# First expert's chunks issued in the routing's program, one set of raw tiles for three stages, splits ahead of biases, rounds tested by a register

### What is the reference?

```python
def reference(x, p, positions, ...):
    h = x
    h = h + hybrid_mixer(rms_norm(h, g_attn[0]), ...)
    h = h + moe(rms_norm(h, g_moe[0]), w_router[0], b_router[0], w_e1[0], b_e1[0], w_e2[0], b_e2[0])
    gate = sigmoid(rms_norm(h, g_ple[0]) @ w_ple_gate[0])
    h = h + gate * (p[0, 0] @ w_ple_proj[0])
    return rms_norm(h, g_final)

def moe(xn, ...):
    top_vals, top_idx = top_k(xn @ w_router + b_router, 4)
    gates = softmax(top_vals)
    # for each token t and each of its four experts e:
    #   u = xn[t] @ w1[e] + b1[e];  glu = min(u[::2], 7);  lin = clip(u[1::2], -7, 7)
    #   out[t] += gate * ((glu * sigmoid(1.702 * glu) * (lin + 1)) @ w2[e] + b2[e])
```

### What was edited?

The six raw tiles of the experts are allocated once for the whole kernel, and the mixer's probabilities and values, as well as the finish's raw gate rows and some of its h tiles, are views of them. SyncE issues the first four chunks of the first expert at the end of the mixer's program, as soon as the table is written; in the expert loop it issues chunks 4 to 11 of a round and then chunks 0 to 3 of the next, after the last round as well. Before the loop, ScalarE and VectorE split chunks ahead of the bias steps. Each engine loads the number of rounds once and tests a round by `passes - p > 0`. The one-block body stands ahead of the two-block body in the code. In the finish, two h tiles are loaded first, the gate matrix comes in four loads of 1 MB instead of eight of 512 KB, and the first gate split waits for all four.

```diff
@@ -65,6 +65,20 @@
 
 
     eng.sem_inc(sem("settled"), 1)
+
+
+EARLY = 4
+
+
+def load_chunk(sp, dram, e, to, c):
+
+    kh, w, g1, g2 = KD // 2, D // 2, 4, 2
+    if c < 2 * g1:
+        of, half, n = dram["w_e1"], c % 2, c // 2
+    else:
+        of, half, n = dram["w_e2"], (c - 2 * g1) // g2, (c - 2 * g1) % g2
+    return sp.dma_start(to[:, :, :], of[0].rearrange("e (k p) n -> p e k n", p=P)
+                        [:, ds(e, 1), half * kh:(half + 1) * kh, n * w:(n + 1) * w].rearrange("p e k n -> p (e k) n"))
 
 
 def phase_mixer(nc, dram, g, sem):
...
@@ -114,15 +128,16 @@
         half_sin = sb("half_sin", [P, HALF])
         qT = [sb(f"qT{j}", [P, T]) for j in range(2)]
         kT = [sb(f"kT{j}", [P, T]) for j in range(2)]
-        v = [sb(f"v{j}", [P, NT, P]) for j in range(2)]
-        prob = [[sb(f"prob{b}{m}", [P, T]) for m in range(2)] for b in range(2)]
-        probT = [[sb(f"probT{b}{m}", [P, NT, P]) for m in range(2)] for b in range(2)]
+        shared = [chunk[:, :, :].rearrange("p k w -> p (k w)")[:, m * T:(m + 1) * T] for chunk in g["raw"] for m in range(2)]
+        prob = [[shared[2 * b + m] for m in range(2)] for b in range(2)]
+        probT = [[shared[4 + 2 * b + m].rearrange("p (a t) -> p a t", t=P) for m in range(2)] for b in range(2)]
+        v = [shared[8 + j].rearrange("p (a t) -> p a t", t=P) for j in range(2)]
         stat = sb("stat", [P, 4, 2, 5])
         o_ss = sb("o_ss", [P, 4])
         o_row = [sb(f"o_row{j}", [P, P]) for j in range(2)]
         o_sq = [sb(f"o_sq{j}", [P, P]) for j in range(2)]
         mix = [sb(f"mix{j}", [P, T]) for j in range(2)]
-        negc = [[sb(f"negc0{m}", [P, T]) for m in range(2)], [sin, cos]]
+        negc = [shared[10:12], [sin, cos]]
         zeros = sb("zeros", [P, D // 4])
         zero_rows = sb("zero_rows", [P, (E_ * T + 2 * P) // P], I32)
         w_r = sb("w_r", [P, KD, E_])
...
@@ -345,6 +360,11 @@
                 if t < 5:
                     clear_rows(18 + t)
             sp.wait_ge(s("cleared"), 16 * 23)
+            sp.wait_ge(s("o"), NG)
+            sp.wait_ge(s("table"), 1)
+            e = sp.value_load(g["table"][0:1, 0:1], min_val=0, max_val=E_ - 1)
+            for c in range(EARLY):
+                load_chunk(sp, dram, e, g["raw"][c], c).then_inc(s("first_chunks"), 16)
 
         @block.scalar
         def _(act):
...
@@ -1128,7 +1148,7 @@
             share(NT - 1)
             dve.wait_ge(s("tabled"), 1)
             own.step(nc.vector.tensor_copy(g["table"][:, 0:3 * NPASS], proj[0:1, 0:3 * NPASS]))
-            own.step(nc.vector.tensor_copy(g["table"][:, 3 * NPASS:], pass_end[0:1, E_ - 1:E_]))
+            nc.vector.tensor_copy(g["table"][:, 3 * NPASS:], pass_end[0:1, E_ - 1:E_]).then_inc(s("table"), 1)
 
 
 def phase_experts(nc, dram, g, sem, free):
...
@@ -1153,7 +1173,7 @@
-        raw = [sb(f"raw{c}", [P, KH, W]) for c in range(RAW)]
+        raw = g["raw"]
...
@@ -1204,23 +1228,23 @@
             for part_ in range(2):
                 sp.dma_start(y[part_ * E_:(part_ + 1) * E_, :, :].rearrange("p b d -> p (b d)"), dram["b_e1"][0]
                              ).then_inc(s("b1"), 16)
-            w1 = dram["w_e1"][0].rearrange("e (k p) n -> p e k n", p=P)
-            w2 = dram["w_e2"][0].rearrange("e (k p) n -> p e k n", p=P)
+            sp.wait_ge(sem("m_first_chunks"), 16 * EARLY)
+            for c in range(EARLY):
+                sp.sem_inc(s(f"w{c}"), 16)
+            passes = total(sp)
             with sp.Fori(0, NPASS - 1) as p:
-                with sp.If(rows_left(sp, p) > 0):
-                    e = expert(sp, p)
-                    for c in range(C):
-
-                        split_done(sp, p - (c < RAW), (c - RAW) % C)
+                with sp.If(passes - p > 0):
+                    e, e_next = expert(sp, p), expert(sp, p + 1)
+                    for c in range(EARLY, C + EARLY):
+                        ahead, c = divmod(c, C)
+                        split_done(sp, p + ahead - (c < RAW), (c - RAW) % C)
                         if (c - RAW) % C >= C - G2:
-                            done(sp, p - 1, c - RAW + C)
-                        if c < 2 * G1:
-                            src, half, n = w1, c % 2, c // 2
-                        else:
-                            src, half, n = w2, (c - 2 * G1) // G2, (c - 2 * G1) % G2
-                        sp.dma_start(raw[c % RAW][:, :, :],
-                                     src[:, ds(e, 1), half * KH:(half + 1) * KH, n * W:(n + 1) * W].rearrange("p e k n -> p (e k) n")
-                                     ).then_inc(s(f"w{c}"), 16)
+                            done(sp, p + ahead - 1, c - RAW + C)
+                        load_chunk(sp, dram, e_next if ahead else e, raw[c % RAW], c).then_inc(s(f"w{c}"), 16)
+            sp.wait_ge(s("done"), C * passes + C)
+            for c in range(EARLY):
+                sp.wait_ge(s(f"w{c}"), 16 * passes + 16)
+            settle(sp, s)
 
         @block.tensor
         def _(pe):
...
@@ -1337,8 +1361,8 @@
             pe.wait_ge(s("padded"), 5)
             for b in range(PB):
                 turn(0, b)
+            passes = total(pe)
             with pe.Fori(0, NPASS - 1) as p:
-                rows = rows_left(pe, p)
 
                 def body_one():
                     pe.wait_ge(s("xT"), PB * p + 2)
...
@@ -1370,11 +1394,11 @@
                     down(p, 3, 2)
                     pe.sem_inc(s("act_turned"), G1)
 
-                with pe.If(rows > 0):
-                    with pe.If(rows > P):
+                with pe.If(passes - p > 0):
+                    with pe.If(rows_left(pe, p) <= P):
+                        body_one()
+                    with pe.Else():
                         body_two()
-                    with pe.Else():
-                        body_one()
 
         @block.scalar
         def _(act):
...
@@ -1392,23 +1416,23 @@
                 act.wait_ge(s("x_turned"), PB * n + PB + b + 1)
                 nc.scalar.activation(xT[:, :, 0, b * P:b * P + m], turned[:, :, 0:m], ACT.Copy).then_inc(s("xT_hi"), 1)
 
+            high(0, 0)
+            high(0, 1)
             act.wait_ge(s("b1_whole"), 1)
             nc.scalar.activation(b1[0:2 * E_, :].rearrange("p (b d) -> p b d", b=2), y[0:2 * E_, :, :], ACT.Copy
                                  ).then_inc(s("b1_hi"), 1)
+            high(0, 2)
+            high(0, 3)
             act.wait_ge(s("b1_turned"), 1)
             nc.scalar.activation(b1_cols[:, :, :, :], b1_ps[:, :, :, :], ACT.Copy).then_inc(s("b1_cols"), 1)
 
             act.wait_ge(s("b1_split"), 1)
             act.wait_ge(s("b1_cols"), 1)
             act.sem_inc(s("y_free"), G2)
-            for c in range(2):
-                high(0, c)
             for b in range(PB):
                 high_x(0, b)
-            for c in range(2, AHEAD + 1):
-                high(0, c)
+            passes = total(act)
             with act.Fori(0, NPASS - 1) as p:
-                rows = rows_left(act, p)
 
                 def y_out(blocks, c):
                     done(act, p, 2 * G1 + G2 + c)
...
@@ -1512,12 +1537,17 @@
-            n = act.value_load(table[0:1, 3 * NPASS:3 * NPASS + 1], min_val=1, max_val=NPASS)
-            act.wait_ge(s("y_out"), 32 * n + 32)
+            act.wait_ge(s("y_out"), 32 * passes + 32)
...
+            low(0, 0)
+            dve.wait_ge(s("b1"), 32)
+            nc.vector.tensor_scalar(y[0:2 * E_, :, 1::2], y[0:2 * E_, :, 1::2], 1.0, None, ALU.add).then_inc(s("b1_whole"), 1)
+            low(0, 1)
+            dve.wait_ge(s("b1_hi"), 1)
+            dve.wait_ge(s("b1_whole"), 1)
+            nc.vector.tensor_tensor(b1[E_:2 * E_, :].rearrange("p (b d) -> p b d", b=2), y[E_:2 * E_, :, :],
+                                    b1[E_:2 * E_, :].rearrange("p (b d) -> p b d", b=2).bitcast(F32), ALU.subtract
+                                    ).then_inc(s("b1_split"), 1)
+            low(0, 2)
+            dve.wait_ge(s("b1_cols"), 1)
+
...
+            select(0)
+            for b in range(PB):
+                low_x(0, b)
             own = Steps(dve, s("y_row"))
...
-            select(0)
-            for c in range(2):
-                low(0, c)
-            for b in range(PB):
-                low_x(0, b)
-            low(0, 2)
+            passes = total(dve)
...
@@ -1666,9 +1690,10 @@
                     if not last:
                         low(p + 1, 2)
 
-                with dve.If(rows > 0):
+                with dve.If(passes - p > 0):
+                    rows = rows_left(dve, p)
                     rows_next = rows_left(dve, p + 1)
-                    for big in (True, False):
+                    for big in (False, True):
                         with (dve.If(rows > P) if big else dve.If(rows <= P)):
                             if big:
                                 body_two()
...
@@ -1701,9 +1726,11 @@
             pool.wait_ge(sem("m_scattered"), 16 * NT * TOPK)
             fetch_numbers(start)
             gather(0)
```

(87 more changed lines are left out.)

### What does the profiler show before the change?

The page is one execution under the profiler, slowest core; times in us unless marked ns, Lnnn a source line. Parts: engine busy times, 40 slices in busy tenths (PEclk is TensorE's granted clock), DMA queues, the critical chain, the costliest instruction groups (busy, mean ns, idle before and its releaser), DMA issues. The chain is left out here.

```text
span 2644.9 us, 38932 instructions
## 1 busy us (share of the span) xinstructions
PE 2448.1 (93%) x12202; PEld 1975.2 (75%) x12203; DVE 1685.6 (64%) x2611; ACT 1373.4 (52%) x1843; POOL 290.5 (11%) x359
## 2 busy tenths in 40 slices
PE   6899999998974999999999999999999999999498
PEld 5566677776863777878887878789788997987266
DVE  6466553344355787766777776876667667667186
ACT  3344444444213666655656655665556555556242
POOL 1111111000141000000000000000000000000144
PEclk9899999998976999999999999999999999999699
DMA  4054424315736999876969876966869666669453
GB/s 124 9 181 144 143 97 144 136 42 188 183 66 236 320 368 348 300 259 217 345 232 353 302 262 216 363 239 218 314 212 325 219 218 247 214 218 337 164 207 128
DMA packets 329641, 584.35 MB, mean 221 GB/s; under 512 B 17528, under 2 KB 106104, under 8 KB 329504
## 3 DMA queue, kind: packets, MB, share of 16 engines
q1 hardware_dynamic: 304000, 502.33, 54.6%
q0 software_dynamic: 16192, 47.11, 5.7%
q10 hardware_dynamic: 9376, 33.95, 3.8%
HBM read 496.79 MB, written 86.56 MB: 221 GB/s over the span
## 5 line engine op out<-in xcount | busy, mean ns | idle before, releaser
L1566 DVE TENSOR_TENSOR e_lo<-e_raw,e_hi 128x2048 fp32r<-128x2048 f32 x346 | 790.5, 2286 | 180.4 <-ACT e_hi L1388 180.2
L1388 ACT ACTIVATE e_hi<-e_raw 128x2048 fp32r<-128x2048 f32 x346 | 658.8, 1912 | 182.2 <-PE e_prod L1326 90.9
L1286 PE MATMUL e_prod<-e_xT,e_hi 128*128 128x448 f32 x1456 | 486.0, 385 | 1.8 <-ACT e_y L1415 1.7
L1288 PE MATMUL e_prod<-e_xT,e_lo 128*128 128x224 f32 x1664 | 410.5, 267 | 0.0
L1264 PE MATMUL e_prod<-e_hi,e_xT 128*128 128x512 f32 x1216 | 398.3, 399 | 3.0 <-issue 3.0
L1288 PEld LDWEIGHTS e_prod<-e_xT,e_lo 128*128 128x128 f32 x1664 | 326.3, 196 | 6.1 <-issue 2.1
L1286 PEld LDWEIGHTS e_prod<-e_xT,e_hi 128*128 128x128 f32 x1456 | 283.3, 195 | 21.6 <-ACT e_y L1415 5.0
L1264 PEld LDWEIGHTS e_prod<-e_hi,e_xT 128*128 128x128 f32 x1216 | 231.4, 190 | 55.3 <-issue 2.2
L1264 PE MATMUL e_prod<-e_lo,e_xT 128*128 128x512 f32 x608 | 242.7, 399 | 0.0
L1326 PE MATMUL e_prod<-e_hi,e_act_hi 128*128 128x512 f32 x568 | 229.6, 404 | 0.0
L1326 PE MATMUL e_prod<-e_hi,e_act_lo 128*128 128x512 f32 x568 | 224.0, 394 | 0.0
(11 more groups left out here) (334 smaller groups left out, 3854.4 us busy)
## 6 DMA issues: line engine op xcount, KB each, us to landing
e_raw<-in_w_e_dram SPq DMA_DIRECT2D x384, 1024.0 KB, 9.8
scratch_y<-m_zeros SPq DMA_DIRECT2D x23, 2048.0 KB, 10.5
scratch_y<-e_y ACTq DMA_DIRECT2D x32, 512.0 KB, 8.2
m_w_raw<-in_w_in_dram SPq DMA_DIRECT2D x24, 512.0 KB, 4.4
scratch_y<-e_y ACTq DMA_DIRECT2D x13, 384.0 KB, 9.6
m_prob<-in_x_dram SPq DMA_DIRECT2D x8, 512.0 KB, 4.0
m_w_raw<-in_w_out_dram SPq DMA_DIRECT2D x8, 512.0 KB, 4.5
m_kT<-in_x_dram SPq DMA_DIRECT2D x8, 512.0 KB, 5.7
```

What stands on the lines that cost most here:

```text
L1286: nc.tensor.matmul(out[:, :, 0:BR], w_hi[:, k, cols], xT[:, kk, :, :], start=kk == 0, stop=False)
L1288: ins = nc.tensor.matmul(out[:, 1, 0:BR], w_lo[:, k, cols], xT[:, kk, 0, :], start=False, stop=False)
L1388: nc.scalar.activation(hi[c % (AHEAD + 1)][:, :, :], raw[c % RAW][:, :, :], ACT.Copy).then_inc(s("hi"), 1)
L1566: nc.vector.tensor_tensor(lo[slot][:, :, :], raw[c % RAW][:, :, :], hi[slot][:, :, :].bitcast(F32), ALU.subtract).then_inc(s("lo"), 1)
```

### What were the times without the change?

| | us |
|---|---|
| median of 3 runs | 2648.87 (2646.36 to 2652.43) |
| profiled execution, own time | 2646.54 |
| profiled execution, span | 2644.9 |
| TensorE matmul busy | 2448.1 (93%) |
| VectorE busy | 1685.6 (64%) |
| ScalarE busy | 1373.4 (52%) |
| mean granted TensorE clock | 0.965 |

### Did it help?

Change in run time: -0.59%.

The kernel after takes 2631.89 us (median of 5 runs, 2630.40 to 2637.14) against 2648.87 us before. The ratio is 0.9941 with a 95% interval of 0.9925 to 0.9956, so it is faster by about 16 us, and 2641 us had been forecast. The experiments ran on three other chips, where the kernel before took 2637.61 to 2639.74 us. Compare ratios there, not times. The whole change was not run on those chips, so a difference between its 0.9941 and the ratio of an experiment holds only as far as ratios carry over from chip to chip. Where two experiments shared a chip, their difference is given as well.

What follows compares the result with a forecast made beforehand. TensorE was taken to set the time inside the expert rounds, so the change could act only at three seams: -5 - 9 + 7 = -7 us, giving 2641 us, with 2627 to 2655 us in 8 of 10 cases.

Steps and rivals of the forecast that it cites:

- this seam: Experts' last store to the finish, 23 us with 18 empty rounds: the register test drops loads, not jumps, gaining 9 us.
- The mis-sized term: Empty rounds at the experts' end: about 1 us each, 18 us in all, of which the register test saves half.
- the experts' start: Before the first expert matmul: early chunks and splits put first gain 5 us; TensorE's 6.02 us loop entry stays.
- The finish: First gate split waits for all four loads, landing some 31 us in: 9 us late, 2 us back, 7 us lost.
- the three seams: Experts' start, experts' end and finish: the only places the change can act, because TensorE stands idle there.
- The way to a slower kernel: Experts' end is barrier and jumps, SyncE's late loads delay the first barrier, finish pays 7 us: 2655 us; slower 0.20.

### Why the prediction came out as it did

**The main cause of the gain is two edits of the expert loop, the register test and the order of TensorE's two bodies; the finish takes part of it back.** The kernel is 0.9941 (0.9925 to 0.9956) of its time before, about 16 us less. The largest piece, 11.4 us, lies between ScalarE's last store of the experts and the finish: 23.08 us before, 11.66 after. ScalarE runs 18 empty rounds there, and with the test on a register instead of a load from the table each takes 0.56 us instead of 1.15. With the row test put back into the changed kernel the stretch was 23.32 us, so it is the test. The forecast read this seam rightly (the loads go, the jumps stay) and estimated 9 us, from SyncE's loop entry of about 1 us a round. The mis-sized term is the round: the old one cost 1.15 us, not 1.0, and the test saves 0.59 of it, not half of 1.0; the load behind the loop goes too.

What the test is worth in the whole time is less certain. Put alone into the kernel before, it gave 6.3 us (2.9 to 9.8). With it taken out of the changed kernel the ratio was 0.9983, which is 0.0042, or 11 us, above the whole change on another chip, but only 0.0021, or some 5 us, above the nearest run on the same chip, the change with the splits moved back. In the traces the start and the rounds are 5 to 7 us longer with the register test than without it, in both pairs; whether the test does that was not shown.

**The step that failed is the experts' start.** The forecast had 5 us gained because the first four chunks are issued in the mixer's program and the splits stand ahead of the bias steps, and it kept the 6.02 us in which TensorE "enters its loop" on the path. The start became 5.2 us shorter (barrier to the second round's first row block, 60.23 to 55.01 us), but that the size agrees is luck. The way up to TensorE's entry into its loop became 3.3 us longer, the entry 5.4 us shorter, and 3.1 us were saved behind the first matmul:

- The 6.02 us were one branch of 6.21 us over the body for rounds with two row blocks, which stood first in TensorE's code, while the first round runs the body for one block. The change swaps the bodies, and the idle time fell to 0.67 us. With this order alone put back the branch took 6.28 us, the first expert matmul came 6.2 us later, and the ratio was 0.9986. That is 0.0032, or 8 us, more than the change with the chunks put back took on the same chip, and 0.0045, or 12 us, more than the whole change on its own. The Trainium skill, "Runtime: NRT & Kernel Launch", section "Instruction fetch mechanics", states that a taken branch to a place that has not been fetched has to wait for its code to come by DMA. The trace fits that: one packet each moved on two instruction queues in those 6 us, beside 2.07 MB of weights.
- The early chunks and the splits did not shorten the way up to that branch. With the splits moved back behind the biases the start was 55.54 us, with the chunks moved back behind the barrier 55.31, both nearly as in the whole change; with both in place and only the order put back it was 59.77, nearly as before. The chunks crawl at 34 to 55 GB/s while GpSimd drains its 32 indirect stores of the token lists, and they hold back the biases, whose loads land 11.5 us after their issue instead of 3.7. Without those stores the chunks moved at 331 to 381 GB/s, but from the barrier to the first expert matmul it was 27.89 us, against 26.70 with the stores on the same chip.
- A second stop of TensorE, of 2.96 us in the first chunk, is gone as well. It is still there with the register test alone, and it did not return with the test, the order, the splits or the chunks put back, one at a time, so its cause stays open.

**The finish cost 9.5 us, 7 had been forecast.** The direction was right: the first gate split waits for all four loads, 33.56 us into the finish instead of 21.94, and about 31 had been forecast. But the wait is the smaller part. With a wait of its own for each load the finish came down by only 1.4 us; with the embedding, its weight and the first gate load also ahead of the h tiles it was 10.2 us shorter, below the length before. Of that 8.8 us lie between those two runs, which shared a chip, and come with the order. The embedding stood behind 1 MB of h, beside gathers whose packets are three times as large (2.40 MB against 0.77 MB for equal counts of packets), and the splits wait for it too. By the times the order is worth 0.0020, or 5 us, on that chip, with overlapping intervals; against the whole change on its own chip, waits and order together are worth 0.0028, or 7 us.

**What no term had.** The forecast let the change act at the three seams alone, but the rounds between them were 4.7 us shorter. The kernel before has two stretches of 3.4 us at a granted clock of 0.50 (1.2 of 2.4 GHz), with TensorE busy throughout, and after each of them a round is about 1.2 us longer; the kernel after has none. Whether the change has anything to do with the clock was not tried, and the change with the embedding loaded first has one such stretch too. A second long branch, of 4.94 us, when the rounds first came back to the one-block body, kept TensorE idle for 2.8 us in the kernel before. In the kernel after the longest branch there took 3.39 us, with 0.2 us of idle time. The long one returned with the order put back (4.78 us), so it goes with the order, but the two rounds behind it are only 0.8 us longer together than after. These explain some 3 of the 4.7 us.

**The way to a slower kernel** that was named, SyncE's late issues holding up the barrier, did not happen: SyncE was through at 793.5 us, GpSimd only at 803.9.

In all: -9 measured as -11.4, -5 as -5.2 by another mechanism, +7 as +9.5, and some -7 us from stretches that had no term, so that the time fell by about 16 us where 7 had been forecast. What stays open is part of the sums: what the register test is worth beyond its seam (5 to 11 us in time, 11.4 at the seam), and what the order of the bodies is worth (8 to 12 us in time, 5 to 6 in its traces).

### What carries over to other kernels?

Where an engine sits idle on "issue" ahead of its first instruction of a loop, look at its sequencer's branches before you shorten its inputs: put the body that runs first directly behind the test. Price an empty round by two instructions of the same line in neighbouring rounds, and keep what does not change between rounds in a register. A load that is issued earlier is worth only what the queues can move then, so read GB/s in that stretch, and ask what the load will hold back behind it. Weigh two variants of a kernel by runs on one chip: here the register test came out at 11 us against a ratio from another chip, and at some 5 against one from the same chip.

### What did the runs show that was not expected?

- A busy DMA share is not bandwidth. While GpSimd drained its indirect stores of single list entries, the queues were at a share of 0.50 to 1.00 and moved 34 to 55 GB/s (75 on another chip); 1 MB chunk loads without those stores moved at 331 to 381.
- GpSimd's DRAIN at the end of the mixer takes 21.7 us before and 22.2 us after, and the barrier waits for it; without the indirect stores it takes 0.05 us. Without the indirect stores the barrier passed 4.17 us behind the table; with them, on the same chip, 11.64.
- One branch over code that had not run yet took 6.2 us on TensorE, and a later one back to a body that had run before took 4.9; the 45 branches of the same line have a median of 169 ns.
